# Memory scores between the query banks, and pools ahead of the retention's transposes, in a two-layer encoder

### What is the reference?

```python
# mixer B, retention: o_f + o_b, group norm per head, swish gate
o = ((o - mu) * lax.rsqrt(var + EPS)).reshape(b, s, h * dh) * norm_g
o = o * jax.nn.silu(gate)
# mixer C, pooling: d = window means minus token
y = jnp.einsum('bsgc,gce->bsge', d, w_pool).reshape(b, s, MIXER_WIDTH) * scale
# mixer D, gated delta rule: per chunk of 64 tokens, a unit lower-triangular solve
sol = lax.linalg.triangular_solve(lmat + jnp.eye(c), rhs, left_side=True, lower=True)
# cross-attention into the memory, 4 heads of 256
scores = jnp.einsum('bshe,bmhe->bhsm', q, k) * (MEM_HEAD_DIM ** -0.5)
p = jax.nn.softmax(scores, axis=-1)
o = jnp.einsum('bhsm,bmhe->bshe', p, v).reshape(b, s, D_MODEL)
return o @ w_o
```

### What was edited?

On TensorE the pools and their map (`diffT`, `yC`) come ahead of the retention's transposes (`yB`), and VectorE takes the two banks in the new order. The scores of heads 0 and 1 are computed behind the query banks 2 and 3, and those of heads 2 and 3 behind them. VectorE takes the heads' maxima and weights in steps, and ScalarE evicts the last query bank after the first exponential. In the routing, the gathered tokens are evicted ahead of the selection weights.

```diff
@@ TensorE, mixers @@
-                pe.wait_ge(mix.ret_done, 1)
-                b = fill("v")
-                for f in range(2):
-                    for t in range(TT):
-                        mm = pe.transpose(b[:, f * T + t * P:f * T + (t + 1) * P], ret_o[:, t * W + f * P:t * W + (f + 1) * P], ident)
-                end("v", mm, "yB")
                 pe.wait_ge(mix.tables_in, 16)
                 b = fill("a")
...
                 end("v", mm, "yC")
+
+                pe.wait_ge(mix.ret_done, 1)
+                b = fill("v")
+                for f in range(2):
+                    for t in range(TT):
+                        mm = pe.transpose(b[:, f * T + t * P:f * T + (t + 1) * P], ret_o[:, t * W + f * P:t * W + (f + 1) * P], ident)
+                end("v", mm, "yB")
@@ TensorE, cross-attention @@
-                for n in range(2):
-                    unit(U_MQ + n)
-                    for f in (0, 2):
-                        feature_major(U_MQ + n, f, xnT, "a", f"memQ{2 * n + f // 2}", [(mix.turned, i + 1) for i in range(4)])
-                    if n == 0:
-                        pe.wait_ge(mix.summed, 2 + own_memory)
-                        sums_by_token(by_chunk(xnf), "v")
-                if not own_memory:
-                    pe.wait_ge(moe_of[l - 1].kv_evac, 8)
-                for h in range(NH):
+                def memory_scores(h):
+
                     need(f"memQ{h}")
                     b = fill("v")
...
                     end("v", mm, "mem_scores")
+
+                if own_memory:
+                    need("memK")
+                else:
+                    pe.wait_ge(moe_of[l - 1].kv_evac, 8)
+                for n in range(2):
+                    unit(U_MQ + n)
+                    for f in (0, 2):
+                        feature_major(U_MQ + n, f, xnT, "a", f"memQ{2 * n + f // 2}", [(mix.turned, i + 1) for i in range(4)])
+                        if n == 1:
+                            memory_scores(f // 2)
+                    if n == 0:
+                        pe.wait_ge(mix.summed, 2 + own_memory)
+                        sums_by_token(by_chunk(xnf), "v")
+                for h in (2, 3):
+                    memory_scores(h)
@@ VectorE @@
-                    for h in range(NH):
+                def maxima_in_psum(heads):
+
+                    for h in heads:
...
+                def weights(k, heads=range(NH)):
+                    for h in heads:
...
                 b = take()
+                taken(v.tensor_tensor(yT[:, 4:6, :], b[:, :].rearrange("p (c t) -> p c t", c=2), wide(cols[:, 2:4], T), ALU.mult))
+                b = take()
                 taken(v.tensor_tensor(yT[:, 2:4, :], b[:, :].rearrange("p (c t) -> p c t", c=2), wide(cols[:, 0:2], T), ALU.mult))
-                b = take()
-                taken(v.tensor_tensor(yT[:, 4:6, :], b[:, :].rearrange("p (c t) -> p c t", c=2), wide(cols[:, 2:4], T), ALU.mult))
...
-                maxima_in_psum()
-                weights(1)
+                for heads, weighed in (((0,), (0,)), ((1, 2), (1,)), ((3,), (2, 3))):
+                    maxima_in_psum(heads)
+                    weights(1, weighed)
...
+                take_gathered(1)
                 v.wait_ge(moe.sel_built, 1)
                 build_selw(gates[:, :, 0:QUAD])
-                take_gathered(1)
@@ ScalarE @@
-                for n in range(2):
-                    for f in range(2):
-                        b = take()
-                        taken(s.mul(memQ[:, 4 * n + 2 * f:4 * n + 2 * f + 2, :], b[:, :].rearrange("p (c t) -> p c t", c=2), 256 ** -0.5))
+                for h in range(3):
+                    b = take()
+                    taken(s.mul(memQ[:, 2 * h:2 * h + 2, :], b[:, :].rearrange("p (c t) -> p c t", c=2), 256 ** -0.5))
                 for h in range(NH):
                     s.wait_ge(mix.maxed, NH + h + 1)
...
                     s.sem_inc(mix.vec_evac, 1)
+                    if h == 0:
+                        b = take()
+                        taken(s.mul(memQ[:, 6:8, :], b[:, :].rearrange("p (c t) -> p c t", c=2), 256 ** -0.5))
```

More of the change, by code:

```diff
@@ L1068, in scores @@
                         v.tensor_scalar(mx[:, h, :], mx[:, h, :], -1.0, None, ALU.mult).then_inc(mix.maxed, 1)
-                def maxima_in_psum():
-                    for h in range(NH):
+                def maxima_in_psum(heads):
+                    for h in heads:
                         b = take()
@@ L1076, in maxima_in_psum @@
                         n_in[0] += 1
-                    done["mem_scores"] = (mix.vec_evac, n_in[0])
-                def weights(k):
-                    for h in range(NH):
+                        done["mem_scores"] = (mix.vec_evac, n_in[0])
+                def weights(k, heads=range(NH)):
+                    for h in heads:
                         v.wait_ge(mix.exped, 2 * (NH * k + h + 1))
```

### What did one profiled run look like?

How to read it: one execution, slowest core, us unless ns; L and a number is a source line. 1 busy time by engine, 2 the same in 40 slices (tenths; PEclk the granted TensorE clock), 3 DMA queues, 4 the chain that set the end, 5 groups by cost and what they waited for, 6 DMA issues and landing times.

```text
span 1548.9 us, 22502 instructions
## 1 busy us (share of the span) xinstructions
PE 1289.8 (83%) x9904; PEld 820.4 (53%) x9904; DVE 338.3 (22%) x800; ACT 221.9 (14%) x433; POOL 111.0 (7%) x83
## 2 busy tenths in 40 slices
PE   8999999998659787787689989999976857757757
PEld 7488888874326353343247668889532413323324
DVE  2265630221010110101113366410211101011012
ACT  2322211210000000000011042321111000100011
POOL 1401101000200000000002013400000000000000
PEclk9999999999889898998899999999999889889788
DMA  9633048449999999999997330293699999999995
GB/s 364 247 110 110 4 166 323 164 162 402 422 421 421 417 417 421 417 421 420 422 403 269 108 110 4 88 401 146 269 421 421 421 422 422 422 422 422 422 422 222
DMA packets 89910, 483.54 MB, mean 312 GB/s; under 512 B 4448, under 2 KB 4960, under 8 KB 40800
## 3 DMA queue, kind: packets, MB, share of 16 engines
q1 hardware_dynamic: 89824, 482.26, 76.8%
HBM read 481.20 MB, written 1.05 MB: 311 GB/s over the span
## 4 chain that ended last, share of the span: by engine, by line
PE 49%; issue 30%; DMA 16%; DVE 2%; SPq 1%; PEldq 1%; ACT 0%; PEld 0%; POOL 0%; POOLq 0%; DVEq 0%
PE bank L402 13%; DMA ring<-in_w_up 12%; PE bank L411 5%; PE bank L688 4%; DMA ring<-in_w_down 4%; PE bank L951 3%; PE bank L485 2%; PE bank L440 2%; PE bank L990 2%; PE bank L923 2%; PE bank L925 2%; PE bank L452 2%; PE bank L900 2%; PE bank L820 1%; PE bank L982 1%
## 5 line engine op out<-in xcount | busy, mean ns | idle before, releaser
L951 PE MATMUL bank<-ring,work 128*32 128x512 f32 x1952 | 303.3, 773 | 200.2 <-DMA ring<-in_w_up 137.4
L951 PEld LDWEIGHTS bank<-ring,work 128*32 128x32 f32 x1952 | 80.5, 137 | 398.0 <-issue 353.9
L402 PE MATMUL bank<-front,ring 128*128 128x256 f32 x704 | 154.9, 380 | 0.0
L402 PEld LDWEIGHTS bank<-front,ring 128*128 128x128 f32 x704 | 133.2, 190 | 18.6 <-issue 1.0
L990 PE MATMUL bank<-ring,work 128*32 128x512 f32 x1024 | 116.5, 595 | 18.5 <-ACT work L1726 10.8
L1442 DVE TENSOR_TENSOR work<-work,bank 128x512 f32<-128x512 f32 x16 | 11.0, 688 | 483.3 <-PE bank L951 483.3
L1447 DVE TENSOR_TENSOR xT<-xT,bank 128x512 f32<-128x512 f32 x64 | 44.0, 688 | 234.9 <-PE bank L1004 234.9
L411 PE MATMUL bank<-ring,front 128*128 128x512 f32 x192 | 83.8, 594 | 0.0
L990 PEld LDWEIGHTS bank<-ring,work 128*32 128x32 f32 x1024 | 30.8, 109 | 84.1 <-issue 67.0
L982 PE MATMUL bank<-xT,const 128*128 128x256 f32 x320 | 73.3, 384 | 0.0
L900 PEld LDWEIGHTS bank<-work,xn 128*128 128x128 f32 x576 | 66.0, 192 | 11.8 <-issue 11.7
(11 more groups left out here) (341 smaller groups left out, 1332.2 us busy)
## 6 DMA issues: line engine op xcount, KB each, us to landing
ring<-in_w_up SPq DMA_DIRECT2D x64, 2048.0 KB, 29.3
ring<-in_w_down SPq DMA_DIRECT2D x60, 2048.0 KB, 27.3
ring<-in_w_gate SPq DMA_DIRECT2D x58, 2048.0 KB, 28.7
ring<-in_w_in SPq DMA_DIRECT2D x10, 2048.0 KB, 15.6
ring<-in_w_out SPq DMA_DIRECT2D x4, 2048.0 KB, 7.9
ring<-in_mem_w_q SPq DMA_DIRECT2D x4, 2048.0 KB, 7.9
ring<-in_mem_w_o SPq DMA_DIRECT2D x4, 2048.0 KB, 23.6
ring<-in_w_down SPq DMA_DIRECT2D x8, 1024.0 KB, 23.3
```

The source lines that it names most:

```text
L402: mm = pe.matmul(b[:, q * T:(q + 1) * T], w[:, ch, (f + q) * P:(f + q + 1) * P], rhsT[:, ch, :], start=ch == 0, stop=ch == DC - 1)
L951: mm = pe.matmul(bank[3 + part][e * SLOTS:(e + 1) * SLOTS, :], xg[:, ch, e * SLOTS:(e + 1) * SLOTS], w[e // 2][:, e % 2, q * DE:(q + 1) * ...
```

### How long did it take before?

| | value |
|---|---|
| time, median of 3 | 1554.26 us (1553.55 to 1554.97) |
| the profiled execution's own time | 1550.67 us |
| its span | 1548.9 us |
| granted TensorE clock, mean | 0.929 of full |
| PE busy | 1289.8 us, 83% |
| DVE / ACT / POOL busy | 338.3 / 221.9 / 111.0 us |
| DMA moved | 483.54 MB, mean 312 GB/s |

### Did it help?

New time over old: 1.0017, so close to no change.

| | before | changed |
|---|---|---|
| median | 1553.8 us (12 runs) | 1556.25 us (12 runs, 1554.99 to 1558.19) |
| ratio, 95% interval | | 1.0017 (1.0010 to 1.0025) |
| profiled execution: time / span | 1550.67 / 1548.9 us | 1555.49 / 1553.7 us |
| mean granted clock | 0.929 | 0.926 |

The change costs about 2.5 us, 0.17%, and the interval lies clear of 1.

A forecast was written before the change was run, and what follows sets the result against it. TensorE was taken to bound both places of the change. The terms +2.6 - 2.3 - 0.6 gave -0.3 us, plus 0.7 for the clock: 1554.6 us, with a range of 1550.8 to 1558.6 held 8 times in 10.

The forecast's parts named there:

- Layer 0, forecast 2.6 us lost: Layer 0's retention and pools: late transposes delay the inverse's seeds, masks and level-one products, about 2.6 us lost.
- Layer 1, forecast 2.3 us won: Layer 1's retention and pools: pools fill TensorE's 3.90 us idle time, seeds do not move, 2.3 us won.
- The prediction's rival: Layer 0's loss stands, layer 1 wins nothing as its clock falls ahead of the inverse: about 1558 us; slower by over 0.2%: 0.17.
- The scores, forecast 0.3 us won in each layer: Memory scores: first turns lose their wait, but copies follow ScalarE's last exponential; weighted values start about 0.3 us sooner per layer.
- earlier eviction of the gathered halves: Routing: the gathered half's eviction already ended before its reader, so nothing is won.
- The clock, forecast 0.7 us lost: New idle stretches of about 2 us, behind which the granted clock may fall: 0.7 us added.

### Why was the prediction right, and where its terms were off?

The forecast was practically no change, 1554.6 us, from a loss in layer 0, an almost equal gain in layer 1, and little from the scores. Its sum was a loss of 0.4 us. The measured time, 1556.25 us against 1553.8, is within 0.2% and inside the range, but the loss is 2.5 us. The order of events was forecast rightly, while every term, with the clock counted apart as in the forecast, was mis-sized the same way, by 0.3 to 0.8 us, and the forecast held because its range was wide enough for that.

**The main cause** of the slowdown is a wait of VectorE. The buffer into which it writes the first step of mixer D's inverse also holds the retention's output until TensorE has transposed it. With pools and pool map ahead of the transposes, layer 0's inverse starts late. Between the same two points the mixers of layer 0 took 41.97 us before and 46.18 after. With the retention's output moved to a part of the buffer that the inverse does not write, and the wait dropped, they took 42.12 us and the kernel 1552.84 us, 2.8 to 3.4 us less than the changed one. With the pools first in layer 0 alone the kernel took 1555.68 us, ratio 1.0018 (1.0009 to 1.0026): this half by itself costs what the whole change costs.

**Layer 0, forecast 2.6 us lost: 4.2 in the profiled execution.** The step was right in its order: transposes late, the seeds late (by 3.5 us), GpSimd's masks behind them, level one behind those. With the pools first in layer 0 alone, in an execution whose clock stayed full there, level one began 2.6 us later than before and ended 2.9 us later, held up by the second mask, and the stretch as a whole was 3.2 us longer. The last 0.3 is a short wait later in the inverse, which an execution with layer 0 in its old order had as well. Another 0.8 us is the granted clock. It fell to its lower level behind the new idle stretch of 1.58 us, and the 64 instructions of level one took 2.88 us where the second mask alone made them 2.37 (2.05 before). The remaining 0.2 us arose later at full clock and is unexplained. The forecast also had level one before start at 151.3 us, by adding a duration to a start; the trace has it at 151.16, since groups of products overlap.

**Layer 1, forecast 2.3 us won: 1.4 in the profiled executions.** TensorE's 3.90 us of idle time was filled as forecast, and the seeds did not move, bound by VectorE's own work. But this term took the products behind them at full clock. In fact a second idle stretch of 2.12 us opened behind the transposes, and the slow clock went with it: the first 64 instructions of the inverse took 3.30 us in place of 2.03. With 9 products that nobody reads in that idle stretch, and 7 in layer 0's, the slow clock was gone in both layers, layer 1's stretch was 0.5 us shorter and layer 0's 0.6, and the kernel took 1551.81 us, ratio 1.0000 (0.9990 to 1.0011). Level one of layer 1 then began 11.44 us behind the broadcasts, where the forecast had put it (11.4). The 0.4 us still missing lie in two other places. Level one took 2.38 us and not 2.05, waiting for the second mask, and before the change it had begun at 934.64, not at 934.8. The prediction's rival had the clock fall ahead of the inverse and take all of layer 1's gain; the fall came, inside the inverse, and took 0.5 us of it. By itself this half of the change is a gain: with pools first in layer 1 alone the kernel took 1551.11 us, ratio 0.9987 (0.9978 to 0.9996).

**The scores, forecast 0.3 us won in each layer: 0.21 and 0.06.** The 0.21 compares executions at full clock; the 0.06 compares two that both had the lower clock behind the scores. TensorE's wait only moved from ahead of the turned weights to behind them, 1.78 us before and 2.04 after, since ScalarE copies the first turned weights only when it is through with the exponential of the last head, and that hangs on the last scores. With this part of the change alone, together with the earlier eviction of the gathered halves, the ratio was 1.0002 (0.9993 to 1.0010). The first expert product came 3.60 us after the gather had begun, before and after: that eviction is worth nothing, as forecast.

**The clock, forecast 0.7 us lost.** This term was too small: put in as one allowance for both layers, where 0.8 us fell on layer 0 and 0.5 us of the hoped-for gain went in layer 1. The Trainium skill, in "TensorE: Matmul & The Clock Gate", section on the HAM clock gate, says that the gate halves the clock of an engine that has been idle, and that its watch runs on without regard to where a kernel starts. By that rule a fall behind a given idle stretch can come in one execution and not in another. The traces agree: the same 1.58 us of waiting was followed by a clock of 0.60 in the changed kernel's execution and by full clock in that of the kernel with pools first in layer 0 alone.

**What the two profiles exaggerate.** Their spans differ by 4.8 us. Of that, 0.3 lies in the first loads, 4.2 in layer 0's mixers, -1.4 in layer 1's, -0.5 in the scores and the first expert stage. 2.2 come behind the second cross-attention, where the execution of the changed kernel met a slow clock that the other did not, before first, then after:

```profile
1084.00:1092.00 8.00, 7.40 (x45) 6.38 (x44) 5.88 (x37) 2.46 (x5) 0.00 (x0) 1.00 0.85 360
```

```profile
1084.00:1092.00 8.00, 8.00 (x37) 7.50 (x37) 4.44 (x27) 2.75 (x4) 0.71 (x1) 0.57 0.97 379
```

A kernel with only pools first in layer 0 met it there for as long (0.59), and so, from 1082 to 1089 us, did the one with the retention's output moved. With only the new scores (0.66 from 1083 to 1088) and with pools first in layer 1 alone (0.57 from 1081 to 1085) it was shorter. So it is no mark of one half of the change. Nor does the change seem to bring more low clock in all: the mean granted clock was 0.926 over 12 executions of the changed kernel and over 35 of the kernel before, though this mean takes in the expert passes too. The three parts run one by one sum to +0.07% by their ratios, the whole measured +0.17%; their intervals, near 0.09% each way, cover the difference.

### What carries over to other kernels?

Before work is moved ahead of a short step, look at who waits for that step on another engine: here transposes of 0.66 us released a buffer to VectorE, and holding them back by 3.7 us cost layer 0 some 3 us. The same edit won where the engine had really been idle (layer 1) and lost where it had not (layer 0), so apply such an order to each layer by its own trace, or take the shared buffer away first. When an idle stretch is filled, see which one comes next: the slow clock moved there in layer 1.

### What did the runs show of the hardware?

- Idle stretches of TensorE of only 1.58 to 2.13 us, in a stream of small products, were followed by the lower clock level (1.2 GHz) for 3 to 4 us in some executions and not in others. In layer 1's inverse all three profiled executions with an unfilled 2.1 us wait had it. In the changed kernel the fall came about 0.6 us (layer 1) and 1.4 us (layer 0) after TensorE had started again.
- With the granted clock at 0.60 over them, 64 instructions of 64x64 took 3.30 us; at the full level 2.03 to 2.08.
- Seven and nine products of 128x128 that nobody reads, 1.73 and 2.27 us of TensorE, were each time followed by full clock, in the one execution profiled, and delayed their followers by less than 0.1 us: the first seed's product came 1.57 us behind the end of the transposes in layer 0 with them and without.
